# Dilated attention: keys and queries projected with features on partitions, and rotated there

## What was changed

Keys and queries of a pair are projected as three tiles of 256 features (`up_tile`, one chunk of 2048 elements each), with features on partitions and tokens along the free dimension. Per step of the contraction and half of the tile, one matmul of 256 columns takes the low weights and one of 512 columns the high weights on both parts of the activations. ScalarE copies the second half of the result out (`dil_cross`), VectorE adds it to the first (`dil_sum`), shuffles features within groups of 32 partitions, and rotates the whole tile by two tables of 256 tokens, which also carry the norm's scale. The 12 transposes of a pair and their copies are gone. Values keep their form and come last in a pair (second in the first pair). Attention of a pair is now wholly within the projections of the next one, the mix after the last value matmul.

```diff
-        cols = at(PLACES)
-        blocks.append(("block", "att_w_kv", None, cols, r(KD)))
-        blocks.append(("block", "att_w_kv", None, at(V_PLACES) + NG * gw, r(KD)))
-        blocks.append(("block", "att_w_q", 0, cols, r(KD)))
+        tiles = np.concatenate([at(PLACES), at(PLACES) + 2 * NG * gw]).reshape(ITEMS // 2, 2 * P)
+        ups = [("block", "att_w", None, cols, r(KD)) for cols in tiles]
+        values = [("block", "att_w", None, at(V_PLACES) + NG * gw, r(KD))]
+        blocks += ups[:1] + values + ups[1:] if b == 0 else ups + values
...
-        d_k = cut(0, NT, PW)
-        d_q = cut(768, NT, PW)
+        d_cross = [cut(i * 512, 2, SEQ) for i in range(2)]
+        d_u, d_sway = cut(1024, 2, SEQ), cut(6144, 2, SEQ)
         d_v = [cut(1536 + i * 768, NT, PW) for i in range(2)]
-        d_t = cut(3072, ITEMS, SEQ)
+        d_t = [cut(at, ITEMS, SEQ) for at in (3072, 8448)]
...
+        d_rope = tables[:, NT * DIL_W:NT * DIL_W + 2 * SEQ].rearrange("p (a s) -> p a s", a=2)
+        each_tile = lambda rows: rows.unsqueeze(1).to_broadcast([P, 2, SEQ])
+        ROPE_SWAP = [*range(ROPE_DIMS // 2, ROPE_DIMS), *range(ROPE_DIMS // 2), *range(ROPE_DIMS, 32)]
...
-            def up_tile(held=None, between=(), merged=True):
+            def up_tile(held=None, between=(), merged=True, acts=(ahl, ahl)):
...
-                                mm = pe.matmul(pair[:, p, f, SEQ:2 * SEQ], wlo[:, slot, sl], ahi[:, k, :], start=k == 0, stop=False, skip_group_check=True)
+                                mm = pe.matmul(pair[:, p, f, SEQ:2 * SEQ], wlo[:, slot, sl], acts[f][:, k, 0, :], start=k == 0, stop=False, skip_group_check=True)
                             else:
-                                both = ahl[:, k, :, :].rearrange("p c s -> p (c s)")
+                                both = acts[f][:, k, :, :].rearrange("p c s -> p (c s)")
...
-                pe.wait_ge(q_lo, 2)
+                pe.wait_ge(q_lo, 4)
                 pe.wait_ge(x_rstd_ready, w.up("x_rstd", NT))
+                for t in range(NT):
+                    pe.matmul(bank[:, 1, t * P:(t + 1) * P], x_rstd[:, t:t + 1].to_broadcast([P, P]), ident[:, :], start=True, stop=True)
...
-            def dil_turn(b):
-                pe.wait_ge(roped, 4 * (b + 1))
-                if b:
-                    pe.wait_ge(pt_act, 2 * b)
-                    pe.wait_ge(pt_dve, 2 * b)
-                for r in range(3):
-                    for i in range(2):
-                        src, tile = (d_k, 2 * r + i) if 2 * r + i < 3 else (d_q, 2 * r + i - 3)
-                        for t in range(NT):
-                            mm = pe.transpose(bank[:, r, (i * NT + t) * P:(i * NT + t + 1) * P],
-                                              src[:, t, tile * P:(tile + 1) * P], ident[:, :])
-                    mm.then_inc(qk_turned, 1)
...
+                if n == LAST:
+                    pe.wait_ge(o_split, b)
+                elif n:
                     pe.wait_ge(pt_act, n)
                     pe.wait_ge(pt_dve, n)
                 else:
-                    pe.wait_ge(o_split, b)
+                    pe.wait_ge(q_lo, KD)
+                    pe.wait_ge(spread_out, w.at("spread"))
+                    pe.wait_ge(phases_out, 1)
...
-                at = {i: nothing for i in range(12)}
+
+                def step(does, h, c=b - 1):
+                    return (lambda: does(c) if h is None else does(c, h)) if b else nothing
+
                 if b == 0:
-                    at[5] = spread_phases
+                    up_tile(held[0], acts=(bhl, bhl))
+                    tokens("a", bhi, blo, between=[nothing, nothing, nothing, spread_phases])
+                    pe.wait_ge(q_lo, KD)
+                else:
+                    up_tile(acts=(bhl, bhl), between=[nothing, nothing, nothing, step(dil_scores, 0)])
+                value_block = w.block - 1
+                up_tile(acts=(bhl, ahl))
+                up_tile(acts=(ahl, ahl), between=[step(dil_pturn, 0), nothing, nothing, step(dil_scores, 1)])
                 if b:
-                    c = b - 1
-                    at[2] = lambda c=c: dil_turn(c)
-                    at[4] = lambda c=c: dil_scores(c, 0)
-                    at[7] = lambda c=c: dil_pturn(c, 0)
-                    at[9] = lambda c=c: dil_scores(c, 1)
-                if b >= 2:
-                    at[0] = lambda c=b - 2: dil_pturn(c, 1)
-                    at[2] = lambda c=b - 2: (dil_mix(c), dil_turn(c + 1))
-                steps = [at[i] for i in range(12)]
-                if b == 0:
-                    first_tokens("a", held[0])
-                else:
-                    tokens("a", bhi, blo, between=steps[0:4])
-                tokens("a", bhi, blo, between=steps[4:8])
-                p = (w.block - 1) % 2
-                d_vpair[b] = (p, w.by[p]["a"])
-                if b == 0:
-                    pe.wait_ge(q_lo, KD)
-                tokens("a", ahi, alo, between=steps[8:12])
+                    tokens("a", bhi, blo, between=[nothing, nothing, step(dil_pturn, 1), step(dil_mix, None)])
+                    value_block = w.block - 1
+                d_vpair[b] = (value_block % 2, w.by[value_block % 2]["a"])
 
             c = PAIRS - 1
             second_free = []
             into = summed_in_pairs(second_free)
-            steps = [lambda: dil_pturn(c - 1, 1), lambda: (dil_mix(c - 1), dil_turn(c)), lambda: (dil_scores(c, 0), dil_scores(c, 1)),
-                     nothing]
+            steps = [lambda: dil_scores(c, 0), lambda: dil_scores(c, 1), nothing, nothing]
...
-            def qk_copy(b):
-                for r in range(3):
-                    act.wait_ge(qk_turned, 3 * b + r + 1)
-                    act.activation(d_t[:, 2 * r:2 * r + 2, :], bank[:, r, :], ACT.Copy).then_inc(qk_out, 1)
+            def dil_cross():
+
+                p, n, _ = w.next_block("v")
+                act.activation(d_cross[p], pair[:, p, :, SEQ:2 * SEQ], ACT.Copy).then_inc(cross_out, 1)
...
+            def phases():
+
+                act.wait_ge(rstd_spread, w.up("spread"))
+                act.activation(ph_rstd, bank[:, 0, 0:NT], ACT.Copy).then_inc(phases_out, 1)
+                act.activation(in_place(rstd_row[:, :]), by_class(bank[:, 1, 0:SEQ]), ACT.Copy).then_inc(spread_out, 1)
+                act.wait_ge(phases_out, 1)
...
             for b in range(PAIRS):
                 c = b - 1
-                if b >= 2:
-                    dil_pt(b - 2, 1)
-                used(1)
-                if b:
-                    qk_copy(c)
-                used(1)
+                passed()
+                dil_cross()
+                catch_up()
                 if b == 0:
                     used(1)
-                    act.wait_ge(rstd_spread, w.up("spread"))
-                    act.activation(ph_rstd, bank[:, 0, 0:NT], ACT.Copy).then_inc(spread_out, 1)
-                    act.wait_ge(spread_out, w.at("spread"))
-                read_block(d_k, PW, scale=ph_rstd)
-                if b:
+                    passed()
+                    phases()
+                    read_values(d_v[0])
+                    catch_up()
+                else:
                     dil_exp(c, 0)
-                if b:
-                    used(1)
-                passed()
+                passed()
+                dil_cross()
+                catch_up()
                 if b:
                     dil_pt(c, 0)
-                catch_up()
-                if b >= 2:
-                    act.wait_ge(pair_mixed, b - 1)
-                read_values(d_v[b % 2])
-                used(1)
+                passed()
+                dil_cross()
+                catch_up()
                 if b:
                     dil_exp(c, 1)
-                passed()
-                read_block(d_q, PW, scale=ph_rstd)
-                catch_up()
+                    used(1)
+                    dil_pt(c, 1)
+                    passed()
+                    catch_up()
+                    if b >= 2:
+                        act.wait_ge(pair_mixed, b - 1)
+                    read_values(d_v[b % 2])
...
-            def rope(buf, p, n):
-
-                v = buf.rearrange("p t (i d) -> p (t i) d", d=ATT_HD)
-                dve.wait_ge(drained_a[p], n)
-                dve.tensor_tensor(d_rc, v[:, :, 0:ROPE_DIMS], dcos, ALU.mult).then_inc(dve_step, 1)
-                dve.tensor_tensor(d_rs, v[:, :, 0:ROPE_DIMS], dsin, ALU.mult).then_inc(dve_step, 1)
-                dve.wait_ge(dve_step, w.up("step", 2))
-                h = ROPE_DIMS // 2
-                dve.tensor_tensor(v[:, :, 0:h], d_rc[:, :, 0:h], d_rs[:, :, h:2 * h], ALU.subtract).then_inc(roped, 1)
-                dve.tensor_tensor(v[:, :, h:2 * h], d_rc[:, :, h:2 * h], d_rs[:, :, 0:h], ALU.add).then_inc(roped, 1)
+            drawn = []
+
+            def dil_sum():
+
+                p, n, _ = w.next_block("v")
+                dve.wait_ge(cross_out, w.up("cross"))
```

(157 more changed lines are left out.)

1 line of the change is left out of this document (removed).

## The computation

```python
def dilated_mixer(h, w_q, w_o, k_sh, v_sh, pos):
    B, S, _ = h.shape
    q = (h @ w_q).reshape(B, S, N_GROUPS, ATT_HEADS, ATT_HEAD_DIM)
    inv_freq = ROPE_THETA ** (-jnp.arange(0, ROPE_DIMS, 2, dtype=jnp.float32) / ROPE_DIMS)
    q = apply_rotary(q, pos, inv_freq)
    outs, lses = [], []
    for gi, (window, dilation) in enumerate(DIL_GROUPS):
        o, l = dilated_group_attention(q[:, :, gi], k_sh[:, :, gi], v_sh[:, :, gi], window, dilation)
        outs.append(o)
        lses.append(l)
    alpha = jax.nn.softmax(jnp.stack(lses, axis=0), axis=0)
    o = jnp.einsum('gbsh,gbshd->bshd', alpha, jnp.stack(outs, axis=0).astype(jnp.float32))
    return o.astype(h.dtype).reshape(B, S, ATT_HEADS * ATT_HEAD_DIM) @ w_o
```

## Baseline

| what | before |
|---|---|
| median of 3 runs | 1230.56 us |
| the profiled execution, its time | 1230.51 us |
| the profiled execution, its span | 1228.7 us |
| granted TensorE clock, mean | 0.998 |
| busy PE, PEld | 1215.9 us (99%), 1087.9 us (89%) |
| busy DVE, ACT, POOL | 799.5 us (65%), 710.0 us (58%), 145.4 us (12%) |
| share of PE in the chain that ended last | 95% |
| dilated attention, first to last transpose of keys and queries | 428.4 to 650.9 us |

### Profiler output for the unedited kernel

One profiled execution on the slowest core, in us unless ns is written; L12 is line 12 of the kernel. 1 busy time (PEld: TensorE's weight loads), 2 busy tenths in 40 slices (PEclk: granted clock), 3 DMA queues, 4 the chain that ended last, 5 costly groups with the idle time before them and its releaser, 6 DMA issues.

```text
span 1228.7 us, 19406 instructions
## 1 busy us (share of the span) xinstructions
PE 1215.9 (99%) x7624; PEld 1087.9 (89%) x7624; DVE 799.5 (65%) x1162; ACT 710.0 (58%) x1053; POOL 145.4 (12%) x182
## 2 busy tenths in 40 slices
PE   8999999999999999999999999999999999999997
PEld 8888888888888999999997888888999898999896
DVE  6566656767667656556556877677666666566664
ACT  6444345655555766665664766566666557566654
POOL 1000001200001000000000410430201410101500
PEclk9999999999999999999999999999999999999999
DMA  9644443655554544444453755554454453453331
GB/s 365 220 154 168 172 157 134 245 190 194 180 203 145 179 157 155 141 147 150 155 173 128 268 206 181 196 196 149 158 179 160 138 206 103 140 192 140 130 138 51
DMA packets 33143, 210.27 MB, mean 171 GB/s; under 512 B 3793, under 2 KB 4066, under 8 KB 15266
## 3 DMA queue, kind: packets, MB, share of 16 engines
q1 hardware_dynamic: 31410, 202.12, 46.9%
q0 software_dynamic: 1504, 6.69, 1.4%
q10 hardware_dynamic: 144, 0.26, 0.1%
HBM read 208.01 MB, written 1.05 MB: 170 GB/s over the span
## 4 chain that ended last, share of the span: by engine, by line
PE 95%; DVE 1%; ACT 1%; issue 1%; DMA 1%; POOL 0%; SPq 0%; DVEq 0%; POOLq 0%; ACTq 0%
PE pair L648 18%; PE pair L650 18%; PE pair L649 18%; PE pair L790 12%; PE pair L784 6%; PE bank L648 3%; PE bank L650 3%; PE bank L649 3%; PE bank L900 1%; PE bank L1054 1%; PE bank L1088 1%; PE bank L1077 1%; PE bank L1103 1%; PE pair L774 1%; DMA raw<-wstream_d 1%
## 5 line engine op out<-in xcount | busy, mean ns | idle before, releaser
L2053 DVE TENSOR_TENSOR wlo<-raw,whi 128x2048 fp32r<-128x2048 f32 (+2 forms) x203 | 428.7, 2115 | 212.5 <-ACT whi L1515 211.7
L1515 ACT ACTIVATE whi<-raw 128x2048 fp32r<-128x2048 f32 (+2 forms) x203 | 359.1, 1772 | 155.3 <-PE pair L650 124.0
L648 PE MATMUL pair<-whi,bhi 128*128 128x384 f32 (+3 forms) x528 | 189.1, 358 | 0.1
L650 PE MATMUL pair<-whi,blo 128*128 128x384 f32 (+3 forms) x528 | 183.7, 348 | 0.0
L649 PE MATMUL pair<-wlo,bhi 128*128 128x384 f32 (+3 forms) x528 | 183.2, 347 | 0.0
L790 PE MATMUL pair<-ahl,whi 128*128 128x512 f32 x640 | 153.2, 391 | 0.0
L648 PE MATMUL pair<-whi,ahl 128*128 128x384 f32 (+3 forms) x416 | 153.2, 368 | 0.0
L650 PE MATMUL pair<-whi,ahl 128*128 128x384 f32 (+3 forms) x416 | 149.0, 358 | 0.0
L649 PE MATMUL pair<-wlo,ahl 128*128 128x384 f32 (+3 forms) x416 | 148.8, 358 | 0.0
L790 PEld LDWEIGHTS pair<-ahl,whi 128*128 128x128 f32 x640 | 117.5, 188 | 22.6
L648 PEld LDWEIGHTS pair<-whi,bhi 128*128 128x128 f32 x528 | 99.4, 188 | 11.9 <-issue 4.2
(11 more groups left out here) (331 smaller groups left out, 1870.2 us busy)
## 6 DMA issues: line engine op xcount, KB each, us to landing
raw<-wstream_d SPq DMA_DIRECT2D x137, 1024.0 KB, 4.8
raw<-wstream_d SPq DMA_DIRECT2D x58, 768.0 KB, 4.4
raw<-wstream_d SPq DMA_DIRECT2D x4, 832.0 KB, 5.2
raw<-wstream_d SPq DMA_DIRECT2D x4, 800.0 KB, 4.3
gain_row<-rows_d POOLq DMA_DIRECT2D x5, 512.0 KB, 4.0
arena<-mem_cols_d POOLq DMA_DIRECT2D x2, 1024.0 KB, 7.8
raw<-wstream_d SPq DMA_DIRECT2D x2, 576.0 KB, 4.0
raw<-wstream_d SPq DMA_DIRECT2D x2, 512.0 KB, 6.2
```

Source lines behind the costliest of these rows:

```text
L648: pe.matmul(out_ap, lhi, rhi, start=first, stop=False, skip_group_check=True)
L650: return pe.matmul(out_ap, llo, rhi, start=False, stop=last, skip_group_check=True)
L1515: act.activation(whi[:, n % RING, 0:width[n]], raw[:, n % RAW, 0:width[n]], ACT.Copy).then_inc(hi_ready, 1)
L2053: dve.tensor_tensor(wlo[:, n % RING, 0:width[n]], raw[:, n % RAW, 0:width[n]], whi[:, n % RING, 0:width[n]].bitcast(F32), ALU.subtract).th ...
```

## Expected

TensorE was taken to set the time, with the mix now waiting for VectorE's chain in pairs 1 to 7: 1230.6 - 10.2 (transposes) + 0.2 (phase matmuls) + 16.9 (stalls) = 1237.5 us, given as 1237, range 1223 to 1244.

## Measured

Run time stayed within half a per cent, down by 0.24%.

| what | before | after |
|---|---|---|
| median (12 runs each) | 1230.57 us | 1227.69 us |
| ratio after to before, 95% interval | | 0.9976, [0.9968, 0.9985] |
| span of the profiled execution | 1228.7 us | 1226.0 us |
| last matmul starts at | 1219.5 us | 1218.4 us |
| period of a pair, first mix to sixth (mean of 5 steps) | 31.72 us | 31.38 us |

What follows compares the result with a forecast made beforehand.

Steps and rivals of the forecast that it cites:

- The projections stay level: Keys and queries of a pair on TensorE: 48 matmuls of 256 and 48 of 512 cost what 96 of 384 did.
- The transposes are on the path and bring 10.2 us: TensorE, all 8 pairs: the 12 transposes of a pair, about 1.28 us, go, -10.2 us.
- The two added matmuls of the phases: TensorE: two small matmuls of the phases come in, +0.2 us.
- VectorE's chain is what the mix waits for: End of each pair: the mix waits for a VectorE chain that can begin only after the pair's first tile.
- The chain takes 25.9 us, and so the stalls are 16.9 us: VectorE's chain, 25.9 us a pair: TensorE stands some 2.6 us in pairs 2 to 7, about 1.3 in pair 1.
- TensorE's own work beside the chain: TensorE's work between the points where VectorE's chain begins and the mix needs it: 23.3 us a pair.
- The end of the stage was valued at zero: End of the stage: less left to do in the output projection, valued at zero beyond the transposes.
- Nothing outside the stage changes: Rest of the kernel: the forecast sum holds no term for it.
- The strongest counter-case named in the prediction: VectorE keeps up through shorter operations or more overlap: chain below 23.3 us, no stalls, 1220.6 us.
- Faster by over 0.2%: Whole kernel: outcome given a chance of 0.24, against 0.11 for within 0.2% and 0.65 for slower by over 0.2%.

## Review

### Why the prediction was wrong

The prediction was 1237.5 us by its sum, given as 1237, slower; measured were 1227.69 us, faster by 2.9 us. The time lies inside the range given, 1223 to 1244, but the forecast direction was wrong.

The main cause of the measured outcome: the 96 transposes that went were worth 10.2 us on TensorE, and 6.6 us of that were given back because the mix of each pair now waits for VectorE. With nine of twelve transposes left out of the old kernel it took 1222.88 us instead of 1230.76, 0.109 us for each. With the new kernel's second copy put ahead of the weight split, so that the mix no longer waits, it took 1221.35 us instead of 1227.69. Both halves are shown by runs. Smaller items took most of what was left (+1.0 at the start of the stage, +0.5 for two added matmuls, +1.2 for projections and scores), so the stage gained 1.0 us. The rest of the 2.7 us between the two profiled executions is 1.6 us at the last store, which has nothing to do with the rotation, and 0.2 us whose cause is open, less 0.1 us lost ahead of the stage.

Point by point:

- **The projections stay level.** It was said that 48 matmuls of 256 columns and 48 of 512 cost what 96 of 384 do. In one pair they took 17.2 us in both traces. Right for a pair.
- **The transposes are on the path and bring 10.2 us.** Right, as above: 10.2 us from start to start in the trace. The two added matmuls of the phases take 0.5 us with the switches around them, not 0.2.
- **VectorE's chain is what the mix waits for.** Right in the mechanism: the copy ends at 547.92 and the mix starts at 548.02 us, and moving the copy alone brings 6.3 us.
- **The chain takes 25.9 us, and so the stalls are 16.9 us. This step failed.** The chain, from the output split to the copy, took 23.9 us. The sizes of its terms were right, since the recorded durations of its 42 instructions add up to 25.8 us. But they were added as if instructions stood end to end, while a 512-element operation recorded with 0.67 us is followed after 0.59 us. An overlap of 0.05 us on average at each instruction made the 2 us. TensorE's own work beside the chain was forecast as 23.3 us and took 23.1. The forecast was a small difference of two large sums, 25.9 less 23.3 us, so 8% too much in one of them made the stall three times too large: 2.6 us a pair for the 0.83 measured in most. The stalls were 6.6 us in all, 10.3 less than forecast, and that alone turns the sign. The Trainium skill, in "Vector Engine (DVE) Microarchitecture Reference", section "Measured stream behaviour on trn2", has an instruction cost 1.0417 ns per column and about 75 ns after queue overlap, an estimated 0.61 us for 512 columns. The trace, with 0.59 us from start to start, agrees.
- **The end of the stage was valued at zero, and its start was left out. This step was mis-sized too, by 2.2 us, where the whole result is 2.9.** The stage starts 1.0 us later, since its first weight chunk, 2048 wide instead of 1536, holds ScalarE and VectorE longer ahead of the last residual work. Another 1.2 us comes out when TensorE's matmuls are added up from start to start over the stage, in the old kernel and in the new one with the copy moved: the projections take 0.6 us more (229.3 instead of 228.7), and the scores 0.6 us more (16.2 instead of 15.7), most of it in the last pair, where two blocks of scores of 1.01 us each stand for one of 1.51. Together: -10.2 + 6.6 + 1.0 + 0.5 + 1.2 is -0.9, and the stage gained 1.0. No run changed these items alone.
- **Nothing outside the stage changes. This was taken for granted, not argued, and it is wrong by 1.6 us.** The old kernel ends with a piece of ScalarE's code being fetched while its last store is issued, and the issue takes 2.44 us. The new program has fewer instructions on ScalarE (1014 recorded instead of 1053), the fetch falls elsewhere, and the issue takes 0.38. With 24 waits that wait for nothing added to the old kernel, it took 1229.11 instead of 1230.76 us. More than half of the measured 2.9 us is therefore no merit of the rotation, which alone would have brought some 1.3 us, or 0.1%. The cause of another 0.2 us, gained between 950 and 970 us, stays open. The Trainium skill, in "Runtime: NRT & Kernel Launch", section "Instruction fetch mechanics", says that the sequencer fetches its next block of code by its own DMA queue while it executes, mostly hidden. In the old kernel's trace this one fetch was not hidden: the issue beside it took 2.44 us instead of 0.38.

The strongest counter-case named in the prediction was that VectorE's chain overlaps more than allowed. It came about by three quarters: of the 2.6 us a pair between the two sums, the overlap took 2.0. Faster by over 0.2% had a chance of 0.24; the kernel became faster by 0.24%, and without the 1.6 us at the last store it would have stayed within 0.2%.

### What to carry to other kernels

Where an engine's chain is to be laid against another's, add distances from start to start, not durations, and treat a difference of some per cent between the two sums as a coin toss: the sign of the forecast hangs on it. An operation that another engine is waiting for goes ahead of work with slack; here one line moved brought more (6.3 us) than the whole change did (2.9). Before a gain of a few microseconds is put down to an edit, look at the last stores in both traces, since where code is fetched moves with the length of the program.

### What the runs showed of the hardware that was not expected

- In the two traces in which an 8 KB piece of ScalarE's code is fetched during the issue of the last store (the old kernel, with all its transposes and with nine of twelve left out), that issue took 2.44 us; in the other five it took 0.38. Lengthening ScalarE's program by 24 instructions took 1.65 us off the whole.
- With one operation more per rotated tile, TensorE stood seven times for 2.26 to 2.29 us ahead of the mix. Five of these gaps were followed by the lower clock level (granted 0.50) for some 3 us, which cost 1.5 us each; two gaps of the same length were not, and neither were the seven gaps of 1.10 to 1.55 us in the new kernel. So of the 18.6 us that this run took more than the new kernel, 7.6 were the clock's.
- The shuffle of 512 elements lasts 0.74 us on VectorE, 0.05 more than a multiplication of the same size.
